# The merge stage of a hybrid encoder: the merged tile in two PSUM banks in place of SBUF

## The chip, the cores and the metric

The kernel runs on all 8 cores of one Trainium2 chip. Each core works on its own span of tokens, with no communication. The time is device microseconds of the slowest core; lower is better.

## The reference

One layer: RMS norm, one input projection of all branches' q, k, v, z and gates g, three attention branches (A differential, B 2-D neighbourhood, C sliding window), and then the part that this change touches:

```python
ya = jnp.einsum('btw,wd->btd', oa * jax.nn.silu(za), w_proj_a[l])
yb = jnp.einsum('btw,wd->btd', ob * jax.nn.silu(zb), w_proj_b[l])
yc = jnp.einsum('btw,wd->btd', oc * jax.nn.silu(zc), w_proj_c[l])
m = jax.nn.sigmoid(ga) * ya + jax.nn.sigmoid(gb) * yb + jax.nn.sigmoid(gc) * yc
x = x + jnp.einsum('btd,de->bte', m, w_out[l])
```

D_MODEL is 1024, each branch is 512 wide, and all is float32. A core has 352 tokens of its own (TM). Each branch's RMS norms are part of the reference too; branch A's output norm is done in the merge stage.

## The kernel before

Everything is held transposed: 128 channels on the partitions, tokens along the free dimension. A float32 matmul is done as three matmuls of rounded parts (type fp32r): high x high, high x low and low x high, where high is a rounded copy and low is the value minus the high part. So both sides of each matmul need a high part and a low part. ScalarE makes the high parts by a copy, and the low parts are subtractions: GpSimd's for weights, VectorE's for activations.

The stages run one after the other: values, queries and keys, attention A, attention B ("gw"), attention C ("sw"), and `stage_merge`, from about 707 us on. Every stage is a block in which each engine runs its own program, in the order in which it is written, with semaphore waits in it.

The weight matmuls of the z and g gates, of the three projections and of the output projection are one list, JOBS. A job is 128 output channels: kind "z" or "g" has 8 contraction tiles (24 matmuls, weights of 512 KB), kind "p" is one branch b of one merged tile d with 4 contraction tiles (12 matmuls, 256 KB), ordered by tile and in it by branch, and kind "y" is one output tile e, with 8 (24 matmuls). The attention stages do the first of them, and the merge stage the last ten g jobs, the 24 p jobs and the 8 y jobs. `job_helpers` has the four steps of a job, with a ring of three weight buffers:

- `load` (line 1032): SyncE waits until the low part of job j-3 is made, and then issues the load of job j. It goes through all jobs before it loads x.
- `high` (line 1042): ScalarE waits for the load and for TensorE's end of job j-3, and copies the high part. It does so for job j+3 when it comes to job j.
- `low` (line 1049): GpSimd subtracts, two SBUF operands.
- `multiply` (line 1060): TensorE, stationary weights, 352 moving columns; the output is one of five PSUM banks, acc0 to acc4, by turns.

In `stage_merge`, for each of the eight merged tiles d:

- `gate` (line 1490): VectorE multiplies the projection in acc by the gate g. For branch 0 the result goes into the merged tile m, for branches 1 and 2 into `part`; then line 1493 adds `part` to m. m has two buffers, by d % 2. Before the change they lie in `space`, a part of the SBUF tensor keep_near, as `part` does.
- `high_m` (line 1420): ScalarE copies the high part of m, after the weight step (line 1042) of the same turn of its loop. That of tile d comes one tile later, after the step for branch 2 of tile d+1; that of the last tile right behind it.
- `low_m` (line 1479): VectorE subtracts, m minus its high part, for tile d-1 after the gates of tile d, and for the last tile at the end.

The y jobs then use m's high and low parts as moving data. In the first of them, y0, TensorE waits before each contraction tile x // 3 for that tile's `low_m` (semaphore m_low). VectorE adds the loaded x to each result (line 1532), and SyncE stores it and loads the x after next (lines 1404 and 1395), into two buffers, each load behind the store of the same buffer.

Earlier in this stage, branch A's output is normed: ScalarE squares a head into the same two buffers of `space` (named `square`, line 1429), TensorE sums over the partitions into two PSUM banks, sums0 and sums1 (line 1552), and ScalarE takes the root (line 1435). That is done for four heads, before the first gate of line 1490. Eight PSUM banks exist; this stage has seven in use, five acc and two sums.

Of the kernel before, what the change touches and what calls it, by code (L numbers as in the profile page):

```python
# [38 lines left out]
TM = 352  # L39
# [1313 lines left out]
def stage_merge(nc, t, const, h, ring, z, g, o, space, space_r, keep):  # L1353
# [17 lines left out]
    with ExitStack() as ctx:  # L1371
        pool = Pool(nc, ctx, "mrg", const["sems"])
        u_hi, u_lo = (space_r[:, x * n_u * TM:(x + 1) * n_u * TM].rearrange("p (n c) -> p n c", c=TM) for x in range(2))
        m, part = [space[:, s * TM:(s + 1) * TM] for s in range(2)], space[:, 2 * TM:3 * TM]
        all_ones = pool.sb("all_ones", [P, P])
        m_hi = pool.sb("m_hi", [P, KD, TM], F32R)
        m_lo = pool.sb("m_lo", [P, KD, TM], F32R)
        xy = [pool.sb(f"xy{s}", [P, TM]) for s in range(2)]

        square, root = m, [part, xy[1][:]]  # L1380
        acc = [pool.ps(f"acc{s}", [P, TM]) for s in range(n_acc)]
        sums = [pool.ps(f"sums{s}", [P, TM]) for s in range(2)]
        squared, summed, rooted, inverted, normed = (pool.sem(n) for n in ("squared", "summed", "rooted", "inverted", "normed"))
        silu_done, u_made, u_high, u_low = pool.sem("silu_done"), pool.sem("u_made"), pool.sem("u_high"), pool.sem("u_low")
        taken, opened, ones_made = pool.sem("taken"), pool.sem("opened"), pool.sem("ones_made")
# [193 lines left out]
def build_program(nc, t):  # L1579
# [10 lines left out]
    with ExitStack() as ctx:  # L1590
# [75 lines left out]
        def load_slide(sp):  # L1666
# [7 lines left out]
        stage_attend_slide(nc, t, const, h, ring, place, range(SLIDE_FROM, MERGE_FROM), space_r,  # L1674
                           slide_dist, slide_dist_in, slide_first, slide_in, o_c)
        stage_merge(nc, t, const, h, ring, z, g, (o_a, o_b, o_c), near, space_r, keep)


# [126 lines left out]
```

## Time and profile before

| | us |
|---|---|
| median of 3 timed runs | 848.88 |
| lowest, highest | 842.34, 933.24 |
| the profiled execution | 842.39 |
| its slowest core's span (core 3) | 840.6 |
| the other cores' spans | 828.6 to 837.0 |

The profile is of one execution. On core 3 the engines are busy for: TensorE matmuls 782.6 us, weight loads of TensorE 737.6, VectorE 480.9, ScalarE 406.4, GpSimd 302.8. Times in the rows are microseconds from the start of the core's span, and L with a number is a line of the kernel. PE is TensorE, DVE VectorE, ACT ScalarE, POOL GpSimd, SP SyncE (SPq its DMA issues). In a name pair, what stands left of the arrow is written and what stands right of it is read: keep_near is `space` (merged tile, part and squares), mrg_acc the five banks, keep_turns the weight parts, keep_x and keep_w_raw the loaded weights, mrg_m_hi and mrg_m_lo the parts of m, mrg_xy the x and y buffers.

### The profile page before, as it was taken

The page shows a single profiled execution, that of the slowest core. Times are in us where ns is not written, and L with a number is a line of the kernel's source. Part 1 is how long each engine was busy: PE and PEld are TensorE (multiplying, and loading weights), DVE is VectorE, ACT ScalarE, POOL GpSimd, SP SyncE. Part 2 cuts the span into 40 slices and gives each one's busy share as a digit, 9 for nine tenths or more (in the row PEclk, how much of TensorE's full clock was granted, in tenths as well). Part 3 has the DMA queues.
Part 4 walks back from the last instruction along what each step waited for, and adds up shares of the span by engine and source line. Part 5 has one row for each costly group of instructions (what it writes and reads, how often), then busy time and mean ns, then how long its engine had stood idle before and what let it go on. Part 6 is the DMA issues. An engine that isn't in the chain of part 4 may idle for free. (4 is left out here: it accounts for less than half of the span.)

```text
span 840.6 us, 13172 instructions; the slowest of 8 cores (828.6 to 840.6 us)
## 1 busy us (share of the span) xinstructions
PE 782.6 (93%) x4906; PEld 737.6 (88%) x4906; DVE 480.9 (57%) x896; ACT 406.4 (48%) x795; POOL 302.8 (36%) x170
## 2 busy tenths in 40 slices
PE   5999999999999999996699999888899999999985
PEld 3788789999999999996588988888789998899985
DVE  3556532118878779972777777124445664846721
ACT  4533431034454456543476666444565667773420
POOL 4100032024354356544554443140013332557751
PEclk8999999999999999998899999998999999999998
DMA  6353334123453545559994562099947222325543
GB/s 195 125 166 139 112 86 132 76 91 107 138 150 106 153 140 167 168 196 231 289 219 113 142 157 73 27 263 253 226 135 225 79 76 76 96 82 149 164 138 112
DMA packets 64945, 121.28 MB, mean 144 GB/s; under 512 B 7281, under 2 KB 40305, under 8 KB 63474
## 3 DMA queue, kind: packets, MB, share of 16 engines
q1 hardware_dynamic: 61570, 108.38, 45.9%
q10 hardware_dynamic: 3312, 12.06, 4.9%
q8 instruction: 40, 0.66, 0.3%
q14 instruction: 23, 0.19, 0.1%
HBM read 95.57 MB, written 24.84 MB: 143 GB/s over the span
## 5 line engine op out<-in xcount | busy, mean ns | idle before, releaser
L1049 POOL TENSOR_TENSOR keep_turns<-keep_x,keep_turns 128x1024 fp32r<-128x1024 f32 (+1 forms) x43 | 88.5, 2061 | 163.3 <-ACT keep_turns L1042 163.3
L691 DVE RECIPROCAL qk_qk<-qk_qk 128x416 f32<-128x416 f32 (+4 forms) x47 | 111.0, 2362 | 22.0 <-ACT qk_qk L648 22.0
L526 POOL TENSOR_TENSOR early_lo<-keep_x,early_hi 128x1024 fp32r<-128x1024 f32 x25 | 60.4, 2414 | 72.1 <-ACT early_hi L522 72.1
L612 POOL TENSOR_TENSOR qk_qk_lo<-qk_qk,qk_qk_hi 128x416 fp32r<-128x416 f32 (+4 forms) x47 | 45.3, 963 | 77.0 <-ACT qk_qk_hi L656 77.0
L719 PE MATMUL qk_acc<-keep_turns,early_hi 128*128 128x416 f32 (+2 forms) x208 | 67.4, 324 | 0.9 <-PEq L142 0.9
L720 PE MATMUL qk_acc<-early_kv_lo,early_hi 128*128 128x416 f32 (+2 forms) x208 | 67.3, 324 | 0.0
L721 PE MATMUL qk_acc<-keep_turns,early_lo 128*128 128x416 f32 (+2 forms) x208 | 67.3, 324 | 0.0
L719 PE MATMUL qk_acc<-keep_q_hi,early_hi 128*128 128x352 f32 (+1 forms) x200 | 65.6, 328 | 1.1 <-POOL early_lo L526 1.0
L720 PE MATMUL qk_acc<-keep_q_lo,early_hi 128*128 128x352 f32 (+1 forms) x200 | 65.5, 327 | 0.0
L721 PE MATMUL qk_acc<-keep_q_hi,early_lo 128*128 128x352 f32 (+1 forms) x200 | 65.4, 327 | 0.0
L833 POOL TENSOR_TENSOR aa_prob<-aa_prob,aa_stat 128x2048 f32<-128x2048 f32 (+1 forms) x12 | 43.2, 3600 | 61.0 <-DVE aa_stat L886 61.0
L438 PE MATMUL val_pair<-early_hi,keep_turns 128*128 128x512 f32 (+1 forms) x152 | 59.3, 390 | 2.9 <-POOL early_lo L321 1.5
L636 ACT ACTIVATE keep_z_early<-qk_acc 128x416 f32<-128x416 f32 (+4 forms) x47 | 21.9, 466 | 75.5 <-PE qk_acc L721 70.6
L1042 ACT ACTIVATE keep_turns<-keep_x 128x1024 fp32r<-128x1024 f32 (+1 forms) x43 | 38.6, 897 | 40.9 <-PE mrg_acc L1060 21.6
L321 POOL TENSOR_TENSOR early_lo<-val_w_raw,early_hi 128x640 fp32r<-128x640 f32 (+1 forms) x12 | 18.4, 1541 | 110.2 <-ACT early_hi L275 110.1
L439 PE MATMUL val_pair<-early_lo,keep_turns 128*128 128x512 f32 (+1 forms) x152 | 57.6, 379 | 0.0
L440 PE MATMUL val_pair<-early_hi,early_kv_lo 128*128 128x512 f32 (+1 forms) x152 | 57.5, 378 | 0.0
L1049 POOL TENSOR_TENSOR keep_turns<-keep_w_raw,keep_turns 128x1024 fp32r<-128x1024 f32 (+1 forms) x21 | 42.1, 2006 | 36.3 <-ACT keep_turns L1042 36.3
L982 PE MATMUL aa_o_ps<-aa_turned,aa_v 128*128 128x128 f32 (+1 forms) x384 | 50.5, 274 | 2.9 <-ACT keep_o_a L911 2.9
L958 PE MATMUL aa_score<-keep_turns 128*128 128x512 f32 (+1 forms) x96 | 42.3, 441 | 10.7 <-PEq L550 5.6
L982 PEld LDWEIGHTS aa_o_ps<-aa_turned,aa_v 128*128 128x128 f32 x384 | 48.6, 191 | 4.2 <-issue 2.6
L896 ACT ACTIVATE aa_prob<-aa_prob,aa_stat 128x2048 f32<-128x2048 f32 (+1 forms) x24 | 48.0, 2000 | 5.3 <-DVE aa_stat L859 5.3
(205 smaller groups left out, 2169.3 us busy)
## 6 DMA issues: line engine op xcount, KB each, us to landing
keep_x<-in_w_qk SPq DMA_DIRECT2D x25, 512.0 KB, 5.1
keep_turns<-k_a SPq DMA_DIRECT2D x16, 512.0 KB, 7.0
keep_turns<-q SPq DMA_DIRECT2D x92, 88.0 KB, 6.3
keep_x<-in_w_mrg ACTq DMA_DIRECT2D x15, 512.0 KB, 4.2
keep_x<-in_x SPq DMA_DIRECT2D x12, 512.0 KB, 3.7
keep_x<-in_w_mrg SPq DMA_DIRECT2D x12, 512.0 KB, 4.6
keep_near<-in_bias_b SPq DMA_DIRECT2D x15, 320.0 KB, 10.5
v_a<-val_v_out SPq DMA_DIRECT2D x16, 256.0 KB, 2.7
```

The source lines that it names most:

```text
L438: pe.matmul(out, hi[:, k, cols], w_hi[:, k, w], start=(k == 0), stop=False)
L439: pe.matmul(out, hi[:, k, cols], w_lo[:, k, w], start=False, stop=False)
L440: last = pe.matmul(out, lo[:, k, cols], w_hi[:, k, w], start=False, stop=(k == KD - 1))
L526: pool_e.tensor_tensor(w_lo[n % n_w], w_raw[n % 2], w_hi[n % n_w].bitcast(F32), ALU.subtract).then_inc(w_low, 1)
L612: pool_e.tensor_tensor(qk_lo[m % 2][:, 0:w], qk[m % 2][:, 0:w], qk_hi[m % 2][:, 0:w].bitcast(F32), ALU.subtract).then_inc(lo_ready, 1)
L691: dve.reciprocal(r[:, 0:w], r[:, 0:w]).then_inc(inv_ready, 1)
L719: pe.matmul(out, w_hi[s][:, k, :], hi[:, k, cols], start=(k == 0), stop=False)
L720: pe.matmul(out, w_hi[s][:, k, :], lo[:, k, cols], start=False, stop=False)
L721: last = pe.matmul(out, w_lo[s][:, k, :], hi[:, k, cols], start=False, stop=(k == KD - 1))
L896: act.activation(p[0:r, :], p[0:r, :], ACT.Exp, bias=st[0:r, 4 + c:5 + c], accum_out=st[0:r, 6 + c:7 + c]).then_inc(exp_done, 1)
L982: last = pe.matmul(o_ps[:, 0:r], v[u // OWN % 2][:, m, :], turned[u % 2][:, m, 0:r], start=(m == 0), stop=(m == KEYS_A - 1))
L1049: pool_e.tensor_tensor(w_lo[j % n][:, 0:ks, :], raw[j % n][:, 0:ks, :], w_hi[j % n][:, 0:ks, :].bitcast(F32), ALU.subtract).then_inc(w_low, 1)
```

## The change

The two buffers of the merged tile m are the PSUM banks sums0 and sums1, in which the sums of squares were made before. The squares stay where they were, in `space`, and so does `part`. One line is added, so that lines behind 1380 have a number one higher.

```diff
-        m, part = [space[:, s * TM:(s + 1) * TM] for s in range(2)], space[:, 2 * TM:3 * TM]
+        square, part = [space[:, s * TM:(s + 1) * TM] for s in range(2)], space[:, 2 * TM:3 * TM]
         all_ones = pool.sb("all_ones", [P, P])
         m_hi = pool.sb("m_hi", [P, KD, TM], F32R)
         m_lo = pool.sb("m_lo", [P, KD, TM], F32R)
         xy = [pool.sb(f"xy{s}", [P, TM]) for s in range(2)]
 
-        square, root = m, [part, xy[1][:]]
+        root = [part, xy[1][:]]
         acc = [pool.ps(f"acc{s}", [P, TM]) for s in range(n_acc)]
         sums = [pool.ps(f"sums{s}", [P, TM]) for s in range(2)]
+        m = [bank[:] for bank in sums]
```

No instruction, wait or place in an engine's order changes; operands do. VectorE's rows for the last merged tile, d = 7, up to the additions of x. Before:

```order
L1490 TENSOR_TENSOR keep_near<-mrg_acc,keep_g 128x352 x2
L1493 TENSOR_TENSOR keep_near<-keep_near 128x352
L1490 TENSOR_TENSOR keep_near<-mrg_acc,keep_g 128x352
L1493 TENSOR_TENSOR keep_near<-keep_near 128x352
L1479 TENSOR_TENSOR mrg_m_lo<-keep_near,mrg_m_hi 128x352 x2
L1532 TENSOR_TENSOR mrg_xy<-mrg_acc,mrg_xy 128x352 x8
```

The same place in the changed kernel:

```order
L1491 TENSOR_TENSOR mrg_sums<-mrg_acc,keep_g 128x352
L1491 TENSOR_TENSOR keep_near<-mrg_acc,keep_g 128x352
L1494 TENSOR_TENSOR mrg_sums<-mrg_sums,keep_near 128x352
L1491 TENSOR_TENSOR keep_near<-mrg_acc,keep_g 128x352
L1494 TENSOR_TENSOR mrg_sums<-mrg_sums,keep_near 128x352
L1480 TENSOR_TENSOR mrg_m_lo<-mrg_sums,mrg_m_hi 128x352 x2
L1533 TENSOR_TENSOR mrg_xy<-mrg_acc,mrg_xy 128x352 x8
```

The first multiplication, the additions and the subtractions name mrg_sums, which is PSUM, where they named keep_near; none moved.

## Rows read from the trace of the kernel before

**Rows 1.** Span and mean granted TensorE clock of two cores.

```profile
core 3: 840.6 us, clock 0.979
...
core 7: 837.0 us, clock 0.985
```

**Rows 2.** The chain that ended last, core 3: start, us, what.

```profile
719.00 74.81 PE mrg_acc L1060 x468
...
794.44 2.19 DVE keep_near L1493
...
799.30 2.56 DVE mrg_m_lo L1479
...
801.91 6.46 PE mrg_acc L1060 x30
...
808.45 1.07 ACT keep_turns L1042
...
812.37 4.03 DMA mrg_xy<-in_x_own
...
835.88 0.53 DVE mrg_xy L1532
```

**Rows 3.** Groups of instructions: ns min/median/max and starts, or busy us, mean ns.

```profile
L1490 DVE TENSOR_TENSOR keep_near<-mrg_acc,keep_g x24: 524/525/525, 751.9 to 796.7; 128x352 f32<-128x352 f32 x24
L1493 DVE TENSOR_TENSOR keep_near<-keep_near x16: 525/526/2182, 754.4 to 797.2; 128x352 f32<-128x352 f32 x16
...
L1479 DVE TENSOR_TENSOR mrg_m_lo<-keep_near,mrg_m_hi x8: 512/1494/2552, 762.6 to 801.8; 128x352 fp32r<-128x352 f32 x8
...
L1424 ACT ACTIVATE keep_g<-mrg_acc 128x352 f32<-128x352 f32 x10 | 4.6, 457 | 1.6 <-PE mrg_acc L1060 1.6
```

**Rows 4.** Timeline of VectorE, core 3: start, us, engine, line, idle before.

```profile
791.91 1.26 DVE L1479 TENSOR_TENSOR mrg_m_lo<-keep_near,mrg_m_hi 128x352 fp32r<-128x352 f32 x1 [0.75 <-ACT mrg_m_hi L1420]
...
793.89 0.52 DVE L1490 TENSOR_TENSOR keep_near<-mrg_acc,keep_g 128x352 f32<-128x352 f32 x1 [0.16 <-PE mrg_acc L1060]
```

**Rows 5.** Timeline of GpSimd, core 3.

```profile
785.07 1.52 POOL L1049 TENSOR_TENSOR keep_turns<-keep_x,keep_turns 128x512 fp32r<-128x512 f32 x1 [0.38 <-ACT keep_turns L1042]
786.97 1.29 POOL L1049 TENSOR_TENSOR keep_turns<-keep_w_raw,keep_turns 128x512 fp32r<-128x512 f32 x1 [0.38 <-ACT keep_turns L1042]
...
793.85 2.40 POOL L1049 TENSOR_TENSOR keep_turns<-keep_w_raw,keep_turns 128x1024 fp32r<-128x1024 f32 x1 [1.06 <-ACT keep_turns L1042]
```

**Rows 6.** TensorE, core 3: timeline, then stretches with busy us and granted clock.

```profile
787.75 7.95 PE L1060 MATMUL mrg_acc<-keep_turns 128*128 128x352 f32 x49
796.39 0.40 PE L1060 MATMUL mrg_acc<-mrg_m_hi,keep_turns 128*128 128x352 f32 x1 [0.69 <-POOL keep_turns L1049]
...
796.39:799.33 2.94, 2.94 (x18) 1.00 0.58 178
799.33:801.91 2.58, 0.16 (x2) 0.91 0.68 197
801.91:804.13 2.22, 2.22 (x8) 0.50 0.75 218
...
808.45:831.60 23.15, 23.09 (x144) 1.00 0.43 132
```

**Rows 7.** ScalarE's timeline and SyncE's issues of weight loads, core 3.

```profile
791.33 0.48 ACT L1420 ACTIVATE mrg_m_hi<-keep_near 128x352 fp32r<-128x352 f32 x1
...
797.62 1.06 ACT L1042 ACTIVATE keep_turns<-keep_x 128x1024 fp32r<-128x1024 f32 x1 [1.22 <-DMA keep_x<-in_w_mrg]
798.59 0.48 ACT L1420 ACTIVATE mrg_m_hi<-keep_near 128x352 fp32r<-128x352 f32 x1
...
798.91 2.92 SPq L1032 DMA_DIRECT2D keep_x<-in_w_mrg  x2
...
keep_x<-in_w_mrg SPq DMA_DIRECT2D x3, 512.0 KB, 4.9
```

**Rows 8.** The chain of core 7, its matmuls behind the same wait.

```profile
799.67 5.12 PE mrg_acc L1060 x30
```

## The prediction

> **What bounds the kernel now.** I first read the spans of the cores: core 3 is the slowest, 840.6 us, and the profiled execution took 842.39 us, so 1.8 us lie around the span [rows 1]. That execution is close to the lowest of the three timed runs (842.34); their median is 848.88, so what I work out against 842.4 stands 0.8% under that median.
>
> Then the chain that ended last on core 3 [rows 2]. From 719.00 to 793.8 it is TensorE without a gap (468 matmuls). Then it leaves TensorE: VectorE additions, the first of them 2.19 us long, a VectorE subtraction of 2.56 us, and TensorE comes back at 801.91. After that: 30 matmuls (6.46 us), ScalarE's high part of a weight tile (1.07), GpSimd's low part of it, and the load of x that SyncE issues behind its last weight load (4.03). Then stores of y and loads of x alternate, until the last addition at 835.88. So the start of this last stretch hangs on the end of the y weight ring, the ring hangs on TensorE's finished jobs, and TensorE hung on the subtraction. Everything behind 801.91 moves with it. In the windows the stretch before that return is 2.58 us long, and TensorE is busy 0.16 us of it [rows 6].
>
> Why is that subtraction 2.56 us? The same shape is 525 ns when VectorE has one operand in PSUM: all 24 of line 1490 took 524 or 525 ns. Those with both operands in SBUF range from 525 to 2182 ns (line 1493) and from 512 to 2552 ns (line 1479) [rows 3]. Set VectorE's rows beside GpSimd's timeline [rows 2, 4, 5]. GpSimd's subtraction starts at 793.85 and ends at 796.25; the VectorE addition that starts at 794.44 and lasts 2.19 us ends at 796.63, some 0.4 us behind GpSimd, as if its data flowed only once GpSimd was done. But the line 1490 multiplication at 793.89, started 0.04 us after GpSimd's, takes 0.52 us. So GpSimd's two-operand instruction holds back a VectorE instruction that reads two SBUF tensors, and leaves alone one that reads PSUM. GpSimd also pays a little: its short subtractions take 1.29 us (786.97), or 1.52 (785.07) where one starts while a VectorE addition runs.
>
> **The change part by part.** Nothing is added, removed or reordered: the 24 multiplications, 16 additions and 8 subtractions stay, with their waits; the merged tile lies in PSUM.
>
> 1. Eight multiplications (branch 0) now read PSUM and SBUF and write PSUM. The other 16 are unchanged. The 16 additions read PSUM and SBUF and write PSUM. No row of before has VectorE writing PSUM. Nearest rows: line 1490 at 525 ns as the lower end (a PSUM operand costs it nothing against line 1493's undisturbed 525), and three times that as an upper end. I take 0.53 us. This hardly matters for the end: TensorE's last projection job is over by 795.70 [rows 6], so the last multiplication and addition run from about 795.8 to 796.9, and what they lead to cannot start before ScalarE is free at 798.6 (point 3). Both could be double as long and stay inside that.
>
> 2. The eight subtractions of line 1479 read PSUM and SBUF and write SBUF. That is the form of line 1490, seen 24 times while GpSimd worked: 0.53 us. All that VectorE gains by it before 793.8 counts for nothing, since TensorE runs there without a gap [rows 2].
>
> 3. What is late next, where the stall goes: the second-last high part. ScalarE takes weight tile y2 at 797.62, when its load has landed, and only then this high part: 798.59 to 799.07 [rows 7]. It reads PSUM now; ScalarE's copy of this size from PSUM (to SBUF) takes 457 ns against this one's 0.48 us [rows 3, 7], nothing that counts. From ScalarE's end to VectorE's start went 0.10 us (791.33 + 0.48 to 791.91, [rows 4, 7]), so the subtraction runs from 799.17 to 799.70, and TensorE starts 0.05 us later, as it does now (799.30 + 2.56 = 801.86, then 801.91, [rows 2]): 799.75 in place of 801.91. **First term: 2.16 us.** TensorE would be ready at 799.32, so 0.43 us of idle time stay. The last subtraction follows to 800.26, while TensorE has three matmuls (0.48 us) to do: even within 0.1 us.
>
> 4. The clock. In the idle stretch the granted clock was 0.91, and in the 2.22 us after it 0.50, that is 1.2 in place of 2.4 GHz; later it is 1.00 [rows 6]. The 30 matmuls took 6.46 us on core 3. On core 7, behind the same kind of wait (its matmuls start at 799.67), 30 took 5.12 us [rows 2, 8]. With 0.43 us of idle time in place of 2.58 I take it that the clock stays up: an earlier gap of 0.69 us at 796.39 left it at 1.00 [rows 6]. **Second term: 6.46 - 5.12 = 1.34 us**, between 0 and that.
>
> 5. What carries the gain to the end: ScalarE's 808.45 comes when TensorE has finished job y1, GpSimd, the last weight load and the x load follow in turn. Cover: the weight tile that ScalarE takes there was issued at 798.91, and these loads take a median of 4.9 us, so it has landed by 803.8; it will be wanted at 808.45 - 3.50 = 804.95. Margin 1.1 us. Behind that, TensorE needs 23.15 us for the six jobs from y2 on and ends around 831.6, the last addition starts at 835.88 [rows 2, 6, 7]: both move alike and the x loads stay the last to arrive.
>
> 6. GpSimd loses its 0.23 us stretches. The load of y2 went out behind one such, so ScalarE's 797.62 could come up to 0.23 us sooner. I count nothing, and keep 0.2 us for the range.
>
> Sum: 2.16 + 1.34 = 3.50 us. 842.4 - 3.5 = **838.9 us**. Core 3 stays the slowest: it ends at 837.1, and core 7, whose clock has little to give back, at 837.0 - 2.2 = 834.8.
>
> One rule speaks against the change. Line 1490 (PSUM and SBUF) and the undisturbed line 1493 (SBUF twice) both take 525 ns [rows 3]. The Trainium skill, VectorE: DVE Perf Modes, section "The TRN2 errata — SBUF-src ops pay a fixed extra latency per instruction", gives VectorE a fixed part of 58 cycles from SBUF and 120 from PSUM, 62 cycles or 65 ns more at 0.96 GHz. By that rule the subtraction at the stall takes 0.59 us and the time is 839.0; by the row, 838.9. The trace does not agree with the rule, so the row decides.
>
> **The rivals.**
>
> A: only the wait goes. The clock falls in spite of the shorter gap, or the slowest core of the next execution is one that had no clock to win back, as core 7. For it: core 7's 5.12 us; against: 1.00 behind the 0.69 us gap. Gain 2.2 us, 840.2.
>
> B: the change does not do what it says, and VectorE stays held behind GpSimd with one operand in PSUM too. Against it stand 24 of 24 undisturbed rows; for it, that these are multiplications whose output goes to SBUF. Then nothing moves: 842.4.
>
> C, slower: VectorE's write into PSUM, beside TensorE's writes into other banks, is slow. The place is the loop over the eight merged tiles, each with five writes and one subtraction. TensorE needs 36 matmuls for a tile, at 23.15 / 144 = 0.161 us [rows 6], 5.79 us. It decides from 5w + 0.53 = 5.79, w = 1.05 us. At w = 1.3 the loop takes 8 x 7.03 = 56.2 us from 751.9 [rows 3], and TensorE would come back at 808.1 in place of 801.9: 848.6. Two per cent slower needs w near 1.6, three times the row. All against it: no VectorE row with a PSUM operand is slow.
>
> That the weight ring's loads take the gain (point 5) would need a landing of more than 6.0 us; it leaves between 838.9 and 842.4, and I put it with A.
>
> **How the numbers follow.** The forecast has a chance of 0.82, A 0.09, B 0.05, C 0.04. The predicted time is the forecast's. By the mechanisms alone it lies between 838.7 (with the 0.2 us) and 840.2. Timed runs of this kernel at 842.34 and 848.88 show a scatter of 6.5 us, so I reach up from 838.9 plus 6.5 to 847, with B inside, and down to 835. A measurement of this kernel tells about 2%, 17 us, from no change: nothing seen here gives back so much (0.01), C can cost it at its far end (0.02), the rest is within 2% (0.97).
>
> **What would show it.** Right: the 16 additions and 8 subtractions all near 0.53 us whatever GpSimd does; GpSimd's short subtractions all near 1.29; TensorE's gap in y0 down from 2.58 to some 0.4 us and waiting on ScalarE's high part by way of line 1480; no clock at 0.50 behind it; the first x load issued near 808.9 in place of 812.37. Wrong: additions stretched behind GpSimd (B), additions above 1 us alone (C), the clock at half behind the short gap (A), or ScalarE waiting for a weight load before y4.

## The result, and the profile after

Ten runs of the changed kernel have a median of 838.76 us (834.96 to 842.68), ten of the kernel before 845.12. The ratio of the comparable runs is 0.995 with a 95% interval of 0.9928 to 0.9972: faster by half a per cent, 4.2 us (2.4 to 6.1), a difference that is real and far inside the 2% that count as no change. The forecast was 838.9 us and a gain of 3.5 us.

The profiled execution took 834.96 us; the spans of cores 3 and 4:

```profile
core 3: 832.8 us, clock 0.978
core 4: 833.2 us, clock 0.989
```

Core 3 is 7.8 us shorter than in [rows 1], which is more than the change did. It reaches the merge stage's long run of matmuls at 713.69 where it was 719.00, and everything ahead of that point is untouched by the change. Two executions differ by such amounts. So I compare from a common point, the end of the last sum-of-squares matmul (line 1552, 1553 in the changed kernel), on every core: how much later the first addition of x starts, and how much later the last one. Means of 8 cores, worked out from the timelines:

| from the end of the last sum-of-squares matmul, us | before | changed |
|---|---|---|
| first matmul of y0 | 77.69 | 77.13 |
| idle time of TensorE behind its 18 first matmuls of y0 | 2.65 | 0.23 |
| the next 30 matmuls (chain) | 5.84 | 5.06 |
| start of the first addition of x | 97.34 | 93.60 |
| start of the last addition of x | 117.61 | 113.83 |

For the changed kernel the 30 matmuls are the mean of the four cores whose chain lists them by themselves. The gain of 3.74 us at the first addition is 0.56 + 2.42 + 0.78 = 3.76, near enough. The first of these terms lies ahead of y0; the part on the prediction comes back to it. (In three of the executions that follow two cores ran slow, with spans of 849.6 to 863.3 us: cores 4 and 5 in f1 and f2, whose means are over the other six, and cores 0 and 1 in e3, whose means are over all eight unless the text says otherwise.)

The instructions of the merged tile on core 3, as in [rows 3] (ns min/median/max, first and last start):

```profile
L1494 DVE TENSOR_TENSOR mrg_sums<-mrg_sums,keep_near x16: 531/533/533, 749.0 to 791.0; 128x352 f32<-128x352 f32 x16
L1491 DVE TENSOR_TENSOR mrg_sums<-mrg_acc,keep_g x8: 532/532/533, 746.4 to 786.6; 128x352 f32<-128x352 f32 x8
L1421 ACT ACTIVATE mrg_m_hi<-mrg_sums x8: 444/448/458, 756.7 to 792.7; 128x352 fp32r<-128x352 f32 x8
L1480 DVE TENSOR_TENSOR mrg_m_lo<-mrg_sums,mrg_m_hi x8: 513/524/525, 757.2 to 793.4; 128x352 fp32r<-128x352 f32 x8
```

No VectorE instruction of the tile is stretched any more: the longest of 32 is 533 ns, where it was 2552 [rows 3]. Those that write PSUM take 8 ns more than the undisturbed 525 of [rows 3].

VectorE, GpSimd and ScalarE of core 3 at the place that [rows 4, 5, 7] show, three timelines:

```profile
788.52 0.53 DVE L1491 TENSOR_TENSOR keep_near<-mrg_acc,keep_g 128x352 f32<-128x352 f32 x1 [1.37 <-PE mrg_acc L1060]
789.08 0.53 DVE L1494 TENSOR_TENSOR mrg_sums<-mrg_sums,keep_near 128x352 f32<-128x352 f32 x1
790.43 0.53 DVE L1491 TENSOR_TENSOR keep_near<-mrg_acc,keep_g 128x352 f32<-128x352 f32 x1 [0.82 <-PE mrg_acc L1060]
790.99 0.53 DVE L1494 TENSOR_TENSOR mrg_sums<-mrg_sums,keep_near 128x352 f32<-128x352 f32 x1
792.93 0.95 DVE L1480 TENSOR_TENSOR mrg_m_lo<-mrg_sums,mrg_m_hi 128x352 fp32r<-128x352 f32 x2 [1.41 <-ACT mrg_m_hi L1421]
```

```profile
785.44 1.29 POOL L1049 TENSOR_TENSOR keep_turns<-keep_x,keep_turns 128x512 fp32r<-128x512 f32 x1 [0.64 <-ACT keep_turns L1042]
787.94 2.42 POOL L1049 TENSOR_TENSOR keep_turns<-keep_w_raw,keep_turns 128x1024 fp32r<-128x1024 f32 x1 [1.20 <-ACT keep_turns L1042]
790.41 4.77 POOL L1049 TENSOR_TENSOR keep_turns<-keep_x,keep_turns 128x1024 fp32r<-128x1024 f32 x2
```

```profile
791.42 1.06 ACT L1042 ACTIVATE keep_turns<-keep_x 128x1024 fp32r<-128x1024 f32 x1 [1.09 <-DMA keep_x<-in_w_mrg]
792.39 0.80 ACT L1421 ACTIVATE mrg_m_hi<-mrg_sums 128x352 fp32r<-128x352 f32 x2
794.84 1.06 ACT L1042 ACTIVATE keep_turns<-keep_w_raw 128x1024 fp32r<-128x1024 f32 x1 [1.65 <-PE mrg_acc L1060]
798.65 1.06 ACT L1042 ACTIVATE keep_turns<-keep_x 128x1024 fp32r<-128x1024 f32 x1 [2.75 <-PE mrg_acc L1060]
```

GpSimd's two long subtractions run from 790.41 to 795.18 without a break, and VectorE adds and subtracts in the middle of them at full speed. Before the two subtractions VectorE waits for ScalarE, not for GpSimd. ScalarE itself came to its high parts only behind weight tile y2, whose load it waited for: the order that the prediction named as late next. Where TensorE still waited, this order is the chain. Core 5, with the longest wait left (0.81 us):

```profile
782.37 4.86 DMA keep_x<-in_w_mrg
...
787.25 1.06 ACT keep_turns L1042
788.31 0.36 ACT mrg_m_hi L1421
...
788.76 0.54 DVE mrg_m_lo L1480
...
789.34 5.08 PE mrg_acc L1060 x30
```

TensorE's windows on core 3, y0's first 18 matmuls, the place of the old gap, and on (length, busy us and matmuls, granted clock):

```profile
core 3: us, PE busy (x) PEld busy (x) DVE busy (x) ACT busy (x) POOL busy (x), PEclk, DMA share, GB/s
790.50:793.40 2.90, 2.90 (x18) 2.81 (x18) 1.46 (x4) 1.77 (x3) 2.90 (x2) 1.00 0.66 199
793.40:793.60 0.20, 0.20 (x3) 0.09 (x1) 0.20 (x2) 0.00 (x0) 0.20 (x1) 1.00 0.06 21
793.60:794.84 1.24, 1.24 (x8) 1.24 (x9) 0.29 (x1) 0.00 (x1) 1.24 (x1) 1.00 0.83 102
794.84:798.65 3.81, 3.81 (x26) 3.81 (x25) 0.00 (x0) 1.06 (x1) 2.73 (x2) 1.00 0.75 230
```

The clock is 1.00, that is 2.4 GHz, all through, where [rows 6] have 0.91 and 0.50. The rest of the chain of core 3, beside [rows 2]:

```profile
790.50 8.07 PE mrg_acc L1060 x48
...
798.65 1.07 ACT keep_turns L1042
...
799.79 2.40 POOL keep_turns L1049
...
802.58 4.49 DMA mrg_xy<-in_x_own
...
815.83 4.01 DMA y<-mrg_xy
...
828.09 0.53 DVE mrg_xy L1533
```

48 matmuls in a row (8.07 us) stand where 18, a gap, and 30 stood. The x load behind the last weight load took 4.49 us where it was 4.03, and one y store 4.01 where its neighbours take 2.5.

### The profile page after: what moved, and what is told of

It is laid out like the page before. It is cut to its first block and busy times, and to the rows that moved or that the text cites. A ratio compares the mean times of both kernels' runs of the same rounds, so it can differ in the third digit from the quotient of the medians.

```text
span 833.2 us, 13172 instructions; the slowest of 8 cores (825.0 to 833.2 us)
## 1 busy us (share of the span) xinstructions
PE 779.3 (94%) x4906; PEld 733.5 (88%) x4906; DVE 468.8 (56%) x896; ACT 406.3 (49%) x795; POOL 299.7 (36%) x170
## 5 line engine op out<-in xcount | busy, mean ns | idle before, releaser
L1049 POOL TENSOR_TENSOR keep_turns<-keep_x,keep_turns 128x1024 fp32r<-128x1024 f32 (+1 forms) x43 | 85.6, 1992 | 157.8 <-ACT keep_turns L1042 157.7
```

Of the source, the lines that this page charges most:

```text
L1049: pool_e.tensor_tensor(w_lo[j % n][:, 0:ks, :], raw[j % n][:, 0:ks, :], w_hi[j % n][:, 0:ks, :].bitcast(F32), ALU.subtract).then_inc(w_low, 1)
```

## The experiments

The theory: a VectorE instruction with two SBUF operands is held behind GpSimd's. That the subtraction for the second-last tile is no longer held is the whole gain, by way of the gap in y0 and the clock behind it.

### e1: only `part` in PSUM

```diff
-        m = [bank[:] for bank in sums]
+        m, part = square, sums[0][:]
```

> Only `part` lies in PSUM (bank sums0); the merged tile m is back in SBUF. So the 16 additions read one PSUM operand, and the 8 subtractions two SBUF operands. Measure: from the end of the last sum-of-squares matmul to the start of the first addition of x, mean of 8 cores: 97.34 us before, 93.60 changed. Theory (only the subtraction for the second-last tile ends TensorE's wait; ScalarE's high part frees it no sooner than GpSimd's instruction begins): additions 0.53 us, subtractions up to 2.5 us, the gap in y0 stays 2.4 to 2.7 us on every core, measure 96.5 to 97.5, time 0 to 1 us under before. Rival (the two stretched additions in the chain, 4.2 us, carry the gain): gap under 1 us, measure 93.5 to 95, time 3 to 4 us under before.

Measured: ratio 1.0002 (0.9964 to 1.0039); first addition at 96.14. The additions are all 0.53 us. But the gap did not stay in its place on every core. On cores 4, 5 and 6 it lay behind 18 matmuls (2.3 to 2.5 us); on the other five the subtraction for d = 6 started while GpSimd was still at y1 and came through ahead of y2, the one for d = 7 was held behind y2, and the gap lay behind 21 matmuls (1.8 to 2.0 us, with 0.3 to 0.4 behind 18 on two of them). Core 0's GpSimd (y1 and y2) and VectorE, and the two waits of its TensorE in y0:

```profile
785.22 5.00 POOL L1049 TENSOR_TENSOR keep_turns<-keep_x,keep_turns 128x1024 fp32r<-128x1024 f32 x2
785.31 0.52 DVE L1494 TENSOR_TENSOR keep_near<-keep_near,mrg_sums 128x352 f32<-128x352 f32 x1
787.24 3.38 DVE L1480 TENSOR_TENSOR mrg_m_lo<-keep_near,mrg_m_hi 128x352 fp32r<-128x352 f32 x2 [1.40 <-ACT mrg_m_hi L1421]
```

```profile
785.40 0.40 PE L1060 MATMUL mrg_acc<-mrg_m_hi,keep_turns 128*128 128x352 f32 x1 [0.75 <-DVE mrg_sums L1491]
...
790.67 0.43 PE L1060 MATMUL mrg_acc<-mrg_m_hi,keep_turns 128*128 128x352 f32 x1 [1.66 <-DVE mrg_m_lo L1480]
```

So "the additions count for nothing" was wrong, by 1.2 us of 3.7 in this measure. Of the 1.2 us, 0.4 lie ahead of y0, which started at 77.29 in the mean here and at 77.69 before; from the start of y0 on it is 0.8 of 3.2. In the kernel before, the stretched additions kept VectorE until GpSimd's y2 had begun (799.27 against 798.84 on core 3); without them the subtraction has a chance to slip in between y1 and y2. The rival, that the additions carry the whole, fell too.

### e2: only the even tiles in PSUM

```diff
-        m = [bank[:] for bank in sums]
+        m = [sums[0][:], square[1]]
```

> m of even tiles (among them the second-last, d = 6) lies in PSUM, m of odd tiles (among them the last) in SBUF. Theory: the subtraction for d = 6 takes 0.53 us, that for d = 7 is held behind GpSimd's y2; the gap in y0 moves from behind 18 matmuls to behind 21 and is 1.3 to 2.2 us, and the measure is 95.5 to 97.0 (before 97.34, changed 93.60): half the tiles give less than half of the gain. Rival (each held instruction costs its share of the time): half the gain, measure about 95.5, with the gap behind 18 matmuls about halved.

Measured: ratio 0.9988 (0.9958 to 1.0019); first addition at 96.24. On all eight cores the large gap moved behind 21 matmuls, 1.46 us, with 0.5 to 1.0 us left behind 18. Core 3's GpSimd (y1, then y2 from 788.36 to 791.00), ScalarE's high part for d = 6, and VectorE:

```profile
785.91 5.09 POOL L1049 TENSOR_TENSOR keep_turns<-keep_x,keep_turns 128x1024 fp32r<-128x1024 f32 x2 [0.16 <-ACT keep_turns L1042]
...
787.81 0.44 ACT L1421 ACTIVATE mrg_m_hi<-mrg_sums 128x352 fp32r<-128x352 f32 x1
...
786.73 2.05 DVE L1494 TENSOR_TENSOR keep_near<-keep_near 128x352 f32<-128x352 f32 x1
788.81 0.52 DVE L1480 TENSOR_TENSOR mrg_m_lo<-mrg_sums,mrg_m_hi 128x352 fp32r<-128x352 f32 x1
789.34 2.04 DVE L1480 TENSOR_TENSOR mrg_m_lo<-keep_near,mrg_m_hi 128x352 fp32r<-128x352 f32 x1
```

The same subtraction twice in a row, while GpSimd runs: 0.52 us with m in PSUM, 2.04 with m in SBUF. This pair shows the hold by itself. The 0.5 us left behind 18 matmuls come from the held addition ahead of it: the high part was ready at 788.25, and VectorE came to the subtraction at 788.81. Half the tiles gave 1.1 us of 3.74, as the theory has it: what is held next takes most of the place of what was freed. e1 and e2 together (2.3 us) are less than the whole; without what lies ahead of y0 each is 0.8 us, 1.6 of 3.2.

### e3: the gap put back without GpSimd

```diff
+                if d == KD - 1:
+                    for x in range(2):
+                        dve.reciprocal(part, part).then_inc(spent, 1)
+                        dve.wait_ge(spent, x + 1)
                 if d:
                     low_m(d - 1)
```

> The changed kernel with two reciprocals of the no longer needed `part` (2.35 us each, discarded) on VectorE ahead of the subtraction for tile 6. Nothing is held behind GpSimd. Theory (the gain is the gap in y0 and what the clock loses behind it, and not something else that PSUM or GpSimd does): the gap is back at 2.6 to 3.1 us, the 30 matmuls behind it take 5.1 us on some cores and 6.6 on others, and the measure is 96.8 to 97.8 (before 97.34). Rival (part of the gain is GpSimd's or ScalarE's shorter work): measure 95 to 96.5. Rival on the clock (it never depended on this gap): 30 matmuls take 5.1 on all cores, measure 95.8 to 96.4.

Measured: first addition at 98.37, 0.6 us above the range (98.00 without cores 0 and 1, 0.2 above it); no ratio could be had, so the trace alone decides. The gap was larger than meant, 2.3 to 3.7 us, 3.26 in the mean. The chain of core 3 and of core 5:

```profile
799.52 5.05 PE mrg_acc L1060 x30
```

```profile
802.89 6.64 PE mrg_acc L1060 x30
```

Six cores show 6.6 us, core 3 5.05, and core 1 7.89. With the gap and the clock of the table, 97.34 + (3.26 - 2.65) + (6.59 - 5.84) - (77.69 - 77.43) = 98.4, where 6.59 and 77.43 are this run's means of the 30 matmuls and of y0's start. So a gap of the same kind, made without GpSimd while m lies in PSUM, costs what the hold cost. The sum is made of this run's own parts and leaves less than 0.1 us for anything else between y0's start and the first addition; y0's start, 0.26 us sooner than before, is within what executions differ by.

### e4: ScalarE's high part ahead of the weight tile

```diff
-                high_w(act, j + 3)
                 if kind == "p" and n[1] == 2 and n[0]:
                     high_m(n[0] - 1)
+                high_w(act, j + 3)
```

> The changed kernel, with ScalarE taking the high part of the merged tile ahead of the weight tile in the turn of its loop, in place of behind it. Theory (what was late next is ScalarE's wait for the load of y2's weights): no gap behind 18 matmuls on any core (changed: 0.3, 0.5 and 0.8 us on three cores), the last high part is then the late one, gap behind 21 matmuls under 0.5; measure 93.2 to 93.6 against 93.60, a gain of 0 to 0.4 us that the time cannot show. Rival (weight tiles, 0.45 us later on ScalarE, now hold TensorE in the p jobs): measure above 94.

Measured: no gap in y0 on any core, first addition at 93.36 and last at 113.04, against 93.60 and 113.83; no ratio could be had. The first addition is as expected, and the difference is no more than two executions of one kernel differ by. ScalarE of core 3:

```profile
781.86 0.45 ACT L1421 ACTIVATE mrg_m_hi<-mrg_sums 128x352 fp32r<-128x352 f32 x1
783.40 1.06 ACT L1042 ACTIVATE keep_turns<-keep_x 128x1024 fp32r<-128x1024 f32 x1 [1.10 <-DMA keep_x<-in_w_mrg]
784.37 0.45 ACT L1421 ACTIVATE mrg_m_hi<-mrg_sums 128x352 fp32r<-128x352 f32 x1
```

The high part for d = 6 now stands ahead of the weight tile of y2 and its wait for the load. What was late next was indeed this order.

### f0, f1, f2: is the gain hidden when the tail is shorter?

f0 is the changed kernel again. f1 (of the kernel before) and f2 (of the changed one) issue two x loads early:

```diff
             for j in range(MERGE_FROM + 5, len(JOBS)):
+                if j == first_p + 12:
+                    sp.wait_ge(normed, H_A)
+                    for e in range(2):
+                        load_x(e)
                 load_w(sp, j)
-            sp.wait_ge(normed, H_A)
-            for e in range(2):
-                load_x(e)
```

> The changed kernel as it is, on the same chip and beside the same runs as the three that follow. Measures, both from the end of the last sum-of-squares matmul, mean of 8 cores: start of the first addition of x (before 97.34, changed 93.60) and start of the last (117.61, 113.83). Theory: 93.3 to 93.9 and 113.0 to 114.2 again, ratio of times 0.993 to 0.998.

> The kernel before, with the first two loads of x issued among the weight loads of the p jobs in place of behind the last one. Theory: the end of the stage was a chain of x loads and y stores behind the last weight load, with TensorE 4 us ahead of it; now it starts 4.1 us sooner and meets TensorE's end. Last addition at 112.4 to 114.0 against 117.61, ratio 0.994 to 0.997. Rival (TensorE's end held it already): 117 to 117.6.

> The changed kernel with the same two loads early. Theory (the gain of the change goes through TensorE's jobs and the weight ring to whatever ends the stage, so it is not hidden when the tail is shorter): last addition 3.3 to 4.2 us sooner than in the kernel before with early loads, that is 108.4 to 110.3; ratio to before 0.989 to 0.992. Rival (with a shorter tail the ring's loads or the stores hold the end, and the change gives under 2 us): 110.5 to 112.

Measured: f0 94.00 and 114.01, the first 0.1 us above its range: a repeat differs by 0.4 us. f1: last addition at 114.85, f2: 112.51. No ratio could be had for these three. Both early-load kernels are slower than expected (f2 lies above the rival's range too), and the change is worth 2.3 us in the last addition, between theory and rival. TensorE's last matmul ended at 112.11 in f1 and at 108.65 in f2, 3.5 us sooner. The stores' part of the chain, core 3 of f2:

```profile
796.50 3.98 DMA y<-mrg_xy
...
800.86 2.88 DMA y<-mrg_xy
...
804.13 2.96 DMA y<-mrg_xy
...
807.49 3.39 DMA y<-mrg_xy
```

With two buffers each later x load still stands behind the store of the same buffer, and SyncE issues the next store only behind that load. So the stores go one after the other, and this chain still set the end, only from an earlier start. Its first store took 3.98 us beside the last weight load (3.87 in f1). On core 3 the first addition that waits for this chain came 2.2 us sooner than in f1, the last only 0.7, since four of f2's next stores took 2.8 to 3.4 us where f1's took 2.5. So a chain of transfers of uneven length can take part of the gain. I had taken the two loads for enough.

### g1, g2: four buffers, so that TensorE alone sets the end

```diff
+        buf = [xy[0][:], xy[1][:]] + [space[:, s * TM:(s + 1) * TM] for s in (3, 4)]
...
             for j in range(MERGE_FROM + 5, len(JOBS)):
+                e = j - (first_p + 9)
+                if 0 <= e < 4:
+                    if e == 0:
+                        sp.wait_ge(normed, H_A)
+                    load_x(e)
                 load_w(sp, j)
```

Additions and stores use buf[e % 4], and each later load goes out behind the store of its buffer, four tiles ahead. g1 has m in SBUF, g2 in PSUM, and they differ in nothing else.

> The kernel before (m in SBUF) with four buffers for x and y (two more in unused SBUF) and the first four loads of x among the weight loads of the p jobs. Every addition then waits for TensorE only. Theory: the last addition starts with TensorE's end, y0's start (77.7) + 18 matmuls (2.9) + the gap (2.65) + 30 matmuls (5.84 in the mean of 8 cores) + 144 matmuls (23.2) = 112.3, so 111.8 to 112.9; ratio to before 0.992 to 0.996.

> The changed kernel (m in PSUM) with the same four buffers and early loads. Theory (with the early loads of two buffers the change gave 2.3 us where 3.3 to 4.2 were expected, since stores and loads still took turns there; with TensorE alone at the end the whole gain shows again): last addition 108.3 to 109.1, 3.4 to 4.2 us ahead of the run before it; ratio to before 0.987 to 0.991. Rival (the change's gain through TensorE is only the 2.3 us): 109.6 or more.

Measured: g1 last addition 112.35, ratio to before 0.9935 (0.9913 to 0.9958); g2 108.58, ratio 0.9905 (0.9868 to 0.9943). VectorE's last additions on core 3 of g1 and of g2:

```profile
828.20 0.53 DVE L1535 TENSOR_TENSOR keep_near<-mrg_acc,keep_near 128x352 f32<-128x352 f32 x1 [3.29 <-PE mrg_acc L1060]
832.01 0.52 DVE L1535 TENSOR_TENSOR keep_near<-mrg_acc,keep_near 128x352 f32<-128x352 f32 x1 [3.29 <-PE mrg_acc L1060]
```

```profile
823.14 0.53 DVE L1536 TENSOR_TENSOR keep_near<-mrg_acc,keep_near 128x352 f32<-128x352 f32 x1 [3.29 <-PE mrg_acc L1060]
826.95 0.52 DVE L1536 TENSOR_TENSOR keep_near<-mrg_acc,keep_near 128x352 f32<-128x352 f32 x1 [3.29 <-PE mrg_acc L1060]
```

Every one waits for TensorE, 3.81 us apart, and for no load. The sum out of gap, clock and matmul counts gave 112.3 for g1. The difference between the two, 3.77 us, is that of the first table, and it came with TensorE as the bound as it did with the transfers: it is gained ahead of whatever ends the stage. The intervals of the two ratios overlap, so this difference is shown by the traces and not by the times. What f2 lost was lost in the chain of transfers.

### f3 and g3: six buffers and the high part first

g2's scheme with six buffers (x_in counted as a whole), and e4's order of ScalarE. g3 is f3 again, beside g1 and g2.

> The changed kernel with six buffers for x and y (four more in the SBUF space that the merge leaves free), six loads of x among the weight loads of the p jobs, and ScalarE's high part ahead of the weight tile. Theory (TensorE alone then sets the end): no addition waits for a load; the last addition starts within 0.3 us of TensorE's last matmul, at 107.5 to 108.3; ratio to before 0.986 to 0.990. Rival (1 MB of x beside the p jobs' weights delays the ring, which is short of DMA there): gaps in TensorE's p jobs, last addition above 109.

> The kernel with m in PSUM, six buffers and the high part ahead of the weight tile once more, beside the other two. Theory: last addition 108.0 to 108.8, within 0.5 us of the run before it (the high part's place is worth the 0.2 us mean gap in y0); ratio to before 0.986 to 0.990.

Measured: last addition at 108.43 and 108.50, and no addition waits for a load; for f3 no ratio could be had, for g3 a ratio to before of 0.9864 (0.9814 to 0.9915). In the traces it is level with g2, 108.50 against 108.58. The intervals of g2 and g3 overlap, so that six buffers and e4's order are better than four is not shown. Against the changed kernel's 0.995 g3's interval is clear, g2's is not. f3's 108.43 is 0.1 over its range.

## Why the prediction was right, and where it was off

**The bound and the hold** (views, points 1 and 2): as stated. e2's pair of subtractions, 0.52 and 2.04 us, shows that one PSUM operand frees VectorE from GpSimd. The write to PSUM, the one cost without a row, was taken as 0.53 us and measured 0.532 and 0.533. By the Trainium skill (VectorE: DVE Perf Modes, section "The TRN2 errata — SBUF-src ops pay a fixed extra latency per instruction"), a PSUM source has a fixed part of 120 cycles where an SBUF source has 58, by estimate 65 ns more. The trace does not agree with this: the additions that now read and write PSUM took 8 ns more, and the subtractions that only read it none.

**First term, the wait** (point 3): the mechanism was right, the size was under. Of the gap 0.43 us should stay. On core 3 next to nothing stayed: the matmul behind the wait started 0.24 us after the one ahead of it, and without a wait it is 0.16. Four of the other cores kept 0.22 to 0.81 us, and the mean of all eight is 0.23 us. ScalarE's high part ended 79.2 us from the common point on core 3 (792.39 + 0.45 - 713.69) where the old trace had 80.1 (799.07 - 719.00). The term measured 2.42 in the mean, against 2.16.

**What the additions do** (points 1 and 3, "what they lead to cannot start before ScalarE is free"): e1 shows them to decide whether the subtraction starts before or behind GpSimd's y2. In the forecast of the whole change this made no difference, since both were freed.

**Second term, the clock** (point 4): 1.34 us was right for core 3 (6.46 to about 5.05, 1.41) and too large for the mean, 0.78, since only four of eight cores had the low clock before. In the traces with m in PSUM and no delay put in, gaps of up to 0.83 us were followed by 30 matmuls in 5.05 to 5.12 us. In e3, with gaps of 2.3 us and more, six cores took 6.6.

**The way to the end** (point 5): ScalarE waited for TensorE at weight tile y4 (798.65, above), not for its load. On core 3 the x load gave back 0.46 us, and its tail was longer by 1.55 us, mostly one store of 4.01 us. Neither is in the sum. In the mean of 8 cores the tail was 20.23 us against 20.27, so nothing was lost there. f2 shows that it could be.

**GpSimd's stretches** (point 6): all its short subtractions near the end take 1.28 or 1.29 us. I gave this nothing, with 0.2 us for the range. y0 started 0.56 us sooner in the first trace; but with m in SBUF the three runs g1, f1 and before have 77.60, 77.16 and 77.69, and with m in PSUM the seven others (e3, e4, f0, f2, f3, g2, g3) 77.33 to 77.59. So most of the 0.56 was this execution; how much is left, if anything, these runs don't tell.

**The sum**: 3.50 us forecast; 4.2 (2.4 to 6.1) by the times, 3.74 at the first addition, 3.77 between g1 and g2. Counted from the start of y0, without what lies ahead of it, the last two are 3.2 and 3.6. The time of 838.9 against 838.76 is closer than the working deserves: I took 842.4 as the base, and the median before turned out as 845.12. That core 3 stays the slowest missed: in the profiled execution core 4 was, by 0.4 us, and which core is slowest changes between the ten executions. Rivals A, B and C: the clock did not fall on any core (A), though four of eight cores had no clock to win back, as A said of core 7; no instruction stayed held (B), writes did not slow (C).

## What to carry to other kernels

Where GpSimd and VectorE both work on two SBUF operands, look at the spread of the durations of one VectorE form. A minimum at the undisturbed time and a maximum a little above the length of GpSimd's instruction (2.55 against 2.40 us here) point to this hold. Moving one operand into a free PSUM bank takes it away, for some 8 ns a write of 352 columns; these runs show it for float32 additions and subtractions alone. What that is worth is read at the one place where TensorE waits on it, and freeing a part of the operands moves the hold to the next one that has two. When a gain has to pass a chain of loads and stores, compare from a common point ahead of the change, core by core: two executions of one kernel differ here by more than the change makes.

## What the runs showed of the hardware that was not expected

- VectorE's held instructions end at a fixed distance from GpSimd's: in the kernel before 93 instructions of the merged tile, on all eight cores, took more than 0.56 us, and each ended 0.38 or 0.39 us behind the end of one of GpSimd's subtractions.
- The clock behind an idle stretch has two outcomes for the same stretch: before, with gaps of 2.55 to 3.06 us, 30 matmuls took 5.06 to 5.13 us on four cores and 6.46 to 6.64 on the other four. In e2, with 0.5 to 1.0 us idle behind 18 matmuls and 1.46 us behind 21, the 27 matmuls that followed took 4.6 us on five cores and 6.1 on three. Why one core and not another stays open.
- VectorE writing PSUM costs 532 to 533 ns for 352 columns against 525 to SBUF, beside TensorE's writes into other banks.
- A store of y (176 KB) took 2.5 us as a rule, and on core 3 4.0 once in the changed kernel's tail, and 3.9 and 4.0 as the first store beside a weight load in f1 and f2.
